# A two-layer encoder with routed experts: the first work item reordered, its row request later, and the last item's closing work divided between VectorE and GpSimd

## The chip, the core and the metric

The kernel runs on one core of a Trainium2 chip. Its time is the device time of one execution in microseconds (us), taken as the median of several runs; less is better. The engines are named as the profile names them: PE is TensorE's matmuls and PEld its weight loads, DVE is VectorE, ACT is ScalarE, POOL is GpSimd, and SP is SyncE, whose queue here only issues DMAs. A "q" behind a name (SPq, ACTq) marks that engine's DMA issues.

## The reference, cut to what matters

Two batches of 256 rows of 1024 numbers pass through two layers. A layer is a token mixer (attention, pooling and convolution, gated and merged), a layer norm, a channel mixer and another layer norm. The channel mixer of the second layer is the part that this change is about: a router picks two of eight experts for each row, and each expert is a gated two-stage product.

```python
def swiglu(x, w_g, w_u, w_d):
    return (jax.nn.silu(x @ w_g) * (x @ w_u)) @ w_d

def moe_swiglu(x, w_router, b_router, w_g, w_u, w_d):
    logits = (x @ w_router).astype(jnp.float32) + b_router.astype(jnp.float32)
    top_v, top_i = lax.top_k(logits, TOP_K)
    top_w = jax.nn.softmax(top_v, axis=-1)
    ...
    for e in range(N_EXPERTS):
        y = y + combine[..., e:e + 1] * swiglu(x, w_g[e], w_u[e], w_d[e])
    return y

        x = layer_norm(ALPHA * x + f, p['ln2_g'][l], p['ln2_b'][l])
```

Here the model width is 1024, an expert's hidden width 1408, and everything is float32.

## The kernel before

All 512 rows lie in SBUF as `X`, four tiles of 128 rows by 1024 (`X[:, tt, :]`). The kernel first works through both token mixers and the dense channel mixer, to about 1037 us of the span. Then comes the router and, from 1056 us, the experts.

**Items.** The rows of one expert are cut into work items of up to 128 rows. The routing tables place each row twice in an array `item_rows` in HBM: eight indirect DMAs on POOL's queue (L1484) scatter `X` there, and each counts on the semaphore `scattered`. An item takes its 128 rows from that array into the tile `rows` (`load_rows` on ACT's queue, L798), multiplies them with the expert's weights, and stores the result to `item_results`. There are ten items before the last here; item 0 has its rows from a selection on PE, not from `item_rows`, so that it need not wait for the scatter. Item `j` asks for the rows of item `j + 1`.

**Pieces.** An expert's weights come in 17 pieces of 0.75 or 1 MB, in a fixed order on SP's queue (L515). Eleven pieces belong to the first stage (two to each of the hidden blocks 0 to 4, one to block 5), six to the second. Fifteen are kept in a ring `eraw` of six slots and are multiplied as a sum of a high and a low part, so each goes through three engines: ACT copies the high part (`e_split`, L786), DVE subtracts it to get the low part (`e_low`, L1164), and PE multiplies (L1845 to L1847). SP requests the next piece for a slot as soon as DVE is through with what was in it. DVE's `e_low(o)` and ACT's `e_split(o)` run four pieces ahead of PE (`ESPL`): the loop step `p` of an item handles piece `p + 4`.

**Hidden blocks.** When PE has finished both pieces of a block `b`, ACT takes a tanh (`hidden_tanh`, L825, tile `eb`), DVE makes the gated product (`hidden_rows`, L1269 and L1273, tiles `eb` and `eh`), PE transposes it (L1813, after the next piece), and ACT and DVE write its high and low part (`hidden_high`, L832, `hidden_low`, L1278). Each engine runs its instructions strictly in the order written, so an instruction that waits holds up all behind it on that engine.

**The last item.** It runs apart from the loop. Meanwhile the results of the earlier items are gathered back: POOL issues eight indirect gathers (L1494) into three buffers in turn (`rows`, `xg`, `yrows`), and DVE adds each to `X` with its weight (`add_rest(g)`, L1340, two for each tile). Gather `g` may start when `add_rest(g - 3)` is done. `last_slots` is nine small operations of DVE that make the index lists of the last item's rows (`sidx`, L1287 to L1296).

**The closing layer norm.** ACT normalizes tiles 0 and 1 (L918); DVE then multiplies by the scale and adds the bias of both (`affine_out`, L1379 and L1380), and works out tiles 3 and 2 whole (`scale_rows`, L1365 to L1367). SP stores each tile when it is ready (L568). Last, DVE adds the last item's own rows to their base (L1397), normalizes them, and POOL scatters them into the outputs (L1506), after all of SP's stores have landed.

Of the kernel before, what the change touches and what calls it, by code (L numbers as in the profile page):

```python
# [30 lines left out]
ALU = mybir.AluOpType  # L31
# [115 lines left out]
def build_trunk(nc, x0, x1, dense_w, expert_gu, expert_dn, consts, slots, vecs, mix, lnrow, wr, br, xd, yd, y0, y1):  # L147
    ctx = ExitStack()
    with ctx:
        def sem(name):  # L150
            return ctx.enter_context(nc.semaphore(name))
# [205 lines left out]
        ff_th, ff_h, ff_hi, ff_lo = sem("ff_th"), sem("ff_h"), sem("ff_hi"), sem("ff_lo")  # L357
        xt_full_a, xt_full_b = sem("xt_full_a"), sem("xt_full_b")
# [110 lines left out]
        def _(sp):  # L469
# [92 lines left out]
            for tt in (0, 1, 3, 2):  # L562
                if tt >= 2:
                    sp.wait_ge(out_pool, TT - tt)
                else:
                    sp.wait_ge(y_ready, tt + 1)
                dst = (y0, y1)[tt // 2]
                sp.dma_start(dst[0, (tt % 2) * P:(tt % 2 + 1) * P, :], X[:, tt, :]).then_inc(out_done, 16)  # L568
# [4 lines left out]
        def _(act):  # L573
# [297 lines left out]
            with act.Fori(0, final) as j:  # L871
                for p in range(N_GUP):
                    if p % 2 == 1 or p == 10:
                        hidden_tanh(p // 2, j)
                    if p == 6:
                        act.wait_ge(scattered, 16 * 2 * TT)
                        load_rows(j + 1)
                    if p % 2 == 0 and p >= 2:
                        if p < 10:
                            hidden_high(p // 2 - 1, j)  # L880
                    e_split(p + ESPL, j)
# [44 lines left out]
        def _(dve):  # L926
# [370 lines left out]

            def item(j, begun=2):

                for p in range(N_GUP):  # L1300
# [4 lines left out]
                    e_low(p + ESPL, j)  # L1305
# [16 lines left out]
            dve.wait_ge(rt_e, 1)  # L1322
            step(V.tensor_scalar(etmp[:, 2, :], etmp[:, 1, :], 1.0, None, ALU.add))
            step(V.reciprocal(mixk[:, 0, :], etmp[:, 2, :]))
            step(V.tensor_tensor(mixk[:, 1, :], etmp[:, 1, :], mixk[:, 0, :], ALU.mult))
# [17 lines left out]
            for p in range(N_GUP):  # L1343
                if p % 2 == 1 or p == 10:
                    hidden_rows(p // 2, final)
                if p + ESPL <= N_SPLIT_LAST:
                    e_low(p + ESPL, final)
                if p == 6:
                    last_slots()
                if p >= 5:  # L1350
                    add_rest(p - 5)
            add_rest(6)
# [35 lines left out]
            affine_out(0)  # L1388
# [17 lines left out]
        def _(pool):  # L1406
# [92 lines left out]
            for tt in range(TT):  # L1499
                pool.wait_ge(z_stored[tt], 16)  # L1500
            pool.indirect_dma_start(out=ybuf[2], out_offset=None, in_=xd,
                                    in_offset=bass.IndirectOffsetOnAxis(ap=sidx[:, 0:1], axis=0)).then_inc(base_in, 16)
            pool.wait_ge(last_ready, 1)
# [474 lines left out]
```

## Time and profile before

| | us |
|---|---|
| median of 3 runs | 1628.71 (1627.12 to 1630.69) |
| the profiled execution | 1630.92 |
| its span, first to last instruction | 1629.1 |
| PE busy | 1584.0 (97% of the span) |
| DVE busy | 1141.4 (70%) |
| ACT busy | 792.5 (49%) |
| POOL busy | 180.9 (11%) |

The profiled execution took 1630.92 us, 1.8 more than its span and 2.2 more than the median of the runs. A busy PE is not PE at its peak: its share counts matmuls at either clock. The profile gives the granted clock of TensorE as a share of 2.4 GHz, 1.00 or 0.50. A row of the timeline has the start, the duration, the engine, the line, the operation with its tiles and shapes, the count, and in brackets how long the engine had idled and what ended that.

### The profile page before, as it was taken

How to read it: one execution, taken by the hardware profiler on the slowest of the kernel's cores; microseconds unless marked ns; L12 is line 12 of the kernel's file. 1: busy time of each engine (PE TensorE's matmuls, PEld its weight loads, DVE VectorE, ACT ScalarE, POOL GpSimd, SP SyncE). 2: the span in 40 equal slices, each digit the busy share in tenths (PEclk: the TensorE clock that was granted, in tenths of full speed). 3: DMA queues.
4: the chain of work that ended last, by engine and by line, in shares of the span. 5: the costliest groups of instructions: out<-in, count | busy, mean ns of one | idle time of the engine just before them, and what ended most of it. 6: DMA issues, size and time to landing. Idle time of an engine off the chain costs nothing.

```text
span 1629.1 us, 20003 instructions
## 1 busy us (share of the span) xinstructions
PE 1584.0 (97%) x7315; PEld 1262.1 (77%) x7315; DVE 1141.4 (70%) x1335; ACT 792.5 (49%) x1083; POOL 180.9 (11%) x114
## 2 busy tenths in 40 slices
PE   8999999999999999999999999889999999999995
PEld 7877778888888888887777788667777777777773
DVE  6888836585343423278888576789988887888876
ACT  5344442253222322153444432667777777777762
POOL 0410004233000000003200043230000000000031
PEclk9999999999999999999999999999999999999998
DMA  5222222315444232212212235199999999999994
GB/s 212 78 91 78 77 92 103 104 65 199 160 188 164 91 129 91 103 66 91 90 66 78 78 117 203 56 376 394 367 393 368 368 375 400 360 367 373 368 402 187
DMA packets 133521, 324.52 MB, mean 199 GB/s; under 512 B 8188, under 2 KB 19836, under 8 KB 132944
## 3 DMA queue, kind: packets, MB, share of 16 engines
q1 hardware_dynamic: 124432, 290.27, 48.5%
q0 software_dynamic: 5872, 21.84, 3.3%
q10 hardware_dynamic: 3152, 11.54, 1.7%
q8 instruction: 42, 0.69, 0.2%
q14 instruction: 23, 0.19, 0.0%
HBM read 297.06 MB, written 27.26 MB: 199 GB/s over the span
## 4 chain that ended last, share of the span: by engine, by line
PE 91%; DVE 3%; DMA 2%; issue 1%; POOL 1%; ACT 1%; ACTq 0%; SPq 0%; DVEq 0%; POOLq 0%
PE bank L1535 15%; PE bank L1537 15%; PE bank L1536 15%; PE bank L1845 8%; PE bank L1847 8%; PE bank L1846 8%; PE bank L1574 4%; PE bank L1575 4%; PE bank L1573 4%; PE bank L1853 3%; PE bank L1813 1%; PE bank L1647 1%; PE bank L1660 1%; POOL item_rows L1484 1%; PE bank L1632 1%
## 5 line engine op out<-in xcount | busy, mean ns | idle before, releaser
L934 DVE TENSOR_TENSOR wlo<-raw,whi 128x1024 fp32r<-128x1024 f32 x170 | 239.8, 1414 | 206.8 <-ACT whi L583 206.4
L1535 PE MATMUL bank<-xth,whi 128*128 128x512 f32 (+1 forms) x976 | 381.3, 391 | 1.6 <-DVE wlo L934 1.6
L1536 PE MATMUL bank<-xtl,whi 128*128 128x512 f32 (+1 forms) x976 | 370.5, 380 | 0.0
L1537 PE MATMUL bank<-xth,wlo 128*128 128x512 f32 (+1 forms) x976 | 370.2, 379 | 0.0
L1164 DVE TENSOR_TENSOR ewlo<-eraw,ewhi 128x2048 fp32r<-128x2048 f32 x129 | 295.3, 2290 | 65.9 <-ACT ewhi L786 65.9
L786 ACT ACTIVATE ewhi<-eraw 128x2048 fp32r<-128x2048 f32 x129 | 246.4, 1912 | 43.0 <-PE bank L1847 43.0
L583 ACT ACTIVATE whi<-raw 128x1024 fp32r<-128x1024 f32 x170 | 178.6, 1051 | 136.7 <-PE bank L1575 123.8
L1535 PEld LDWEIGHTS bank<-xth,whi 128*128 128x128 f32 x976 | 183.9, 188 | 50.4 <-issue 8.5
L1536 PEld LDWEIGHTS bank<-xtl,whi 128*128 128x128 f32 x976 | 184.0, 188 | 36.8 <-issue 3.8
L1537 PEld LDWEIGHTS bank<-xth,wlo 128*128 128x128 f32 x976 | 183.8, 188 | 35.3
L1845 PE MATMUL bank<-ewhi,xgh 128*128 128x512 f32 (+1 forms) x440 | 169.6, 385 | 0.6 <-DVE xgl L1245 0.6
L1847 PE MATMUL bank<-ewhi,xgl 128*128 128x512 f32 (+1 forms) x440 | 163.6, 372 | 0.0
L1846 PE MATMUL bank<-ewlo,xgh 128*128 128x512 f32 (+1 forms) x440 | 163.4, 371 | 0.0
L1845 PEld LDWEIGHTS bank<-ewhi,xgh 128*128 128x128 f32 x440 | 84.1, 191 | 16.4 <-DVE ewlo L1164 1.9
L1846 PEld LDWEIGHTS bank<-ewlo,xgh 128*128 128x128 f32 x440 | 84.0, 191 | 15.7 <-issue 2.2
L1847 PEld LDWEIGHTS bank<-ewhi,xgl 128*128 128x128 f32 x440 | 83.7, 190 | 14.5
L643 ACT ACTIVATE gates<-bank,hvec 128x512 f32<-128x512 f32 x48 | 33.0, 687 | 126.4 <-PE bank L1537 126.4
L1022 DVE SCALAR_TENSOR_TENSOR cv<-hpad,vec,cv 128x512 f32<-128x512 f32 x120 | 89.9, 750 | 3.1
L1164 DVE TENSOR_TENSOR ewx<-eraw,ewx 128x2048 fp32r<-128x2048 f32 x32 | 73.1, 2285 | 0.0
L1575 PE MATMUL bank<-whi,hl 128*128 128x512 f32 x176 | 68.5, 389 | 0.0
L1573 PE MATMUL bank<-whi,hh 128*128 128x512 f32 x176 | 68.5, 389 | 0.0
L1574 PE MATMUL bank<-wlo,hh 128*128 128x512 f32 x176 | 68.5, 389 | 0.0
(300 smaller groups left out, 2376.1 us busy)
## 6 DMA issues: line engine op xcount, KB each, us to landing
eraw<-expert_gu SPq DMA_DIRECT2D x121, 1024.0 KB, 8.1
raw<-dense_w SPq DMA_DIRECT2D x170, 512.0 KB, 3.5
eraw<-expert_dn SPq DMA_DIRECT2D x44, 1024.0 KB, 9.7
eplain<-expert_dn SPq DMA_DIRECT2D x22, 768.0 KB, 10.9
item_rows<-zero POOLq DMA_DIRECT2D x8, 1024.0 KB, 4.6
rows<-item_rows ACTq DMA_DIRECT2D x10, 512.0 KB, 6.0
item_results<-yrows ACTq DMA_DIRECT2D x10, 512.0 KB, 6.8
lngb<-lnrow SPq DMA_DIRECT2D x3, 1024.0 KB, 5.5
```

Of the source, the lines that this page charges most:

```text
L583: nc.scalar.activation(whi[:, g % SPL, :], raw[:, g % RAW, :], ACT.Copy).then_inc(hi_done, 1)
L786: nc.scalar.activation(parts(o)[0][:, 0:n], raw_slot(o)[:, 0:n], ACT.Copy).then_inc(e_hi, 1)
L934: V.tensor_tensor(wlo[:, g % SPL, :], raw[:, g % RAW, :], whi[:, g % SPL, :], ALU.subtract).then_inc(lo_done, 1)
L1164: V.tensor_tensor(lo[:, 0:n], raw_slot(o)[:, 0:n], hi[:, 0:n], ALU.subtract).then_inc(e_lo, 1)
L1535: mm(out, wh, xh, start=first, stop=False)
L1536: mm(out, wh, xl, start=False, stop=False)
L1537: return mm(out, wl, xh, start=False, stop=last)
L1573: mm(out, ah[:, k, t], wh, start=(k == 0), stop=False)
L1574: mm(out, ah[:, k, t], wl, start=False, stop=False)
L1845: mm(out, ah[:, k, :], wh, start=(k == 0), stop=False)
L1846: mm(out, ah[:, k, :], wl, start=False, stop=False)
L1847: ins = mm(out, al[:, k, :], wh, start=False, stop=(k == last - 1))
```

## The change

In the first item, DVE's three small operations that make the mixing weights (`mixk`) move from ahead of the item to behind its loop over pieces, and `e_low(4)` moves from ahead of `hidden_rows(0)` to behind it. In every item but the last, ACT asks for the next item's rows at step 8 in place of step 6, with the wait for the scatter that stands ahead of it. In the last item DVE takes `add_rest(0)` ahead of `e_low(9)`, `hidden_rows(3)` and `add_rest(1)` ahead of `e_low(10)`, and `last_slots` only ahead of the last two sums. At the end, POOL does the scale and bias of tile 0, with a semaphore of its own (`y_first`), and SP stores tile 1 ahead of tile 0.

```diff
-            for tt in (0, 1, 3, 2):
+            for tt in (1, 0, 3, 2):
                 if tt >= 2:
                     sp.wait_ge(out_pool, TT - tt)
+                elif tt == 1:
+                    sp.wait_ge(y_ready, 1)
                 else:
-                    sp.wait_ge(y_ready, tt + 1)
+                    sp.wait_ge(y_first, 1)
...
-                    if p == 6:
+                    if p == 8:
                         act.wait_ge(scattered, 16 * 2 * TT)
                         load_rows(j + 1)
...
+            def mix_weights():
+
+                dve.wait_ge(rt_e, 1)
+                step(V.tensor_scalar(etmp[:, 2, :], etmp[:, 1, :], 1.0, None, ALU.add))
+                step(V.reciprocal(mixk[:, 0, :], etmp[:, 2, :]))
+                step(V.tensor_tensor(mixk[:, 1, :], etmp[:, 1, :], mixk[:, 0, :], ALU.mult))
...
             def item(j, begun=2):
...
-                    e_low(p + ESPL, j)
+                    if begun > 0 or p > 0:
+                        if begun == 0 and p == 1:
+                            e_low(ESPL, j)
+                        e_low(p + ESPL, j)
+                if begun == 0:
+                    mix_weights()
...
             for p in range(N_GUP):
                 if p % 2 == 1 or p == 10:
                     hidden_rows(p // 2, final)
-                if p + ESPL <= N_SPLIT_LAST:
+                if p == 5:
+                    add_rest(0)
+                if p < 6:
                     e_low(p + ESPL, final)
-                if p == 6:
-                    last_slots()
-                if p >= 5:
+                if p == 7:
+                    add_rest(1)
+                    e_low(N_SPLIT_LAST, final)
+                    add_rest(2)
+                if p >= 8:
                     add_rest(p - 5)
+            last_slots()
             add_rest(6)
             add_rest(7)
...
-            affine_out(0)
             affine_out(1)
...
+            pool.wait_ge(in_ln3, 16)
+            pool.wait_ge(out_norm, 1)
+            step(G.tensor_tensor(X[:, 0, :], X[:, 0, :], lngb[:, 0, :], ALU.mult))
+            G.tensor_tensor(X[:, 0, :], X[:, 0, :], lngb[:, 1, :], ALU.add).then_inc(y_first, 1)
             pool.wait_ge(last_ready, 1)
```

In the order of DVE at the start of the first item, the rows on `ewx` and `ewlo` are `e_low`, those on `eb` and `eh` are `hidden_rows(0)`. Before:

```order
L1164 TENSOR_TENSOR ewx<-eraw,ewx 128x2048
L1323 TENSOR_SCALAR etmp<-etmp 128x4
L1324 RECIPROCAL mixk<-etmp 128x4
L1325 TENSOR_TENSOR mixk<-etmp,mixk 128x4
L1164 TENSOR_TENSOR ewlo<-eraw,ewhi 128x2048
L1269 SCALAR_TENSOR_TENSOR eb<-eb,bank 128x256
L1273 SCALAR_TENSOR_TENSOR eh<-eb,bank 128x256
L1164 TENSOR_TENSOR ewlo<-eraw,ewhi 128x2048
```

The same place of DVE in the changed kernel:

```order
L1167 TENSOR_TENSOR ewx<-eraw,ewx 128x2048
L1272 SCALAR_TENSOR_TENSOR eb<-eb,bank 128x256
L1276 SCALAR_TENSOR_TENSOR eh<-eb,bank 128x256
L1167 TENSOR_TENSOR ewlo<-eraw,ewhi 128x2048 x2
L1281 TENSOR_TENSOR htl<-bank,hth 128x256
```

`hidden_rows(0)` now follows `e_low(3)` at once, with `e_low(4)` and `e_low(5)` together behind it.

In the order of DVE in the last item, L1340 is `add_rest`, and the rows on `mslot`, `skip` and `sidx` are `last_slots`. Before, from `e_low(10)` on; the two rows that follow are `hidden_rows(3)`:

```order
L1164 TENSOR_TENSOR ewlo<-eraw,ewhi 128x2048
L1287 COPY mslot<-bank 128x4
L1289 TENSOR_SCALAR skip<-mslot 128x1
L1290 TENSOR_SCALAR skip<-mslot 128x1
L1291 TENSOR_TENSOR skip<-skip,mslot 128x1
L1292 TENSOR_TENSOR skip<-skip 128x1
L1293 TENSOR_SCALAR skip<-skip 128x1
L1294 TENSOR_TENSOR skip<-skip 128x1
L1295 CAST sidx<-mslot 128x1
L1296 CAST sidx<-skip 128x2
L1340 SCALAR_TENSOR_TENSOR X<-xg_109,wrest,X 128x1024
L1267 REGISTER_ALU
```

The changed kernel there, from `add_rest(0)` (L1351 now) on:

```order
L1351 SCALAR_TENSOR_TENSOR X<-rows,wrest,X 128x1024
L1165 REGISTER_ALU
L1167 TENSOR_TENSOR ewlo<-eraw,ewhi 128x2048
L1270 REGISTER_ALU
L1272 SCALAR_TENSOR_TENSOR eb<-eb,bank 128x256
L1276 SCALAR_TENSOR_TENSOR eh<-eb,bank 128x256
L1351 SCALAR_TENSOR_TENSOR X<-xg_109,wrest,X 128x1024
L1165 REGISTER_ALU
L1167 TENSOR_TENSOR ewlo<-eraw,ewhi 128x2048
L1351 SCALAR_TENSOR_TENSOR X<-yrows,wrest,X 128x1024
```

`hidden_rows(3)` and `add_rest(1)` now stand ahead of `e_low(10)`, and the nine small rows are gone from between.

At the end, L1395 and L1396 are the two operations of `affine_out` on DVE in the changed kernel, where before there were four rows (L1379 and L1380, twice); L1381 begins `scale_rows`:

```order
L1389 RECIPROCAL rstd<-rstd 128x1
L1390 TENSOR_TENSOR nmr<-mom,rstd 128x1
L1395 TENSOR_TENSOR X<-X,lngb 128x1024
L1396 TENSOR_TENSOR X<-X,lngb 128x1024
L1381 RECIPROCAL rstd<-rstd 128x1
L1382 SCALAR_TENSOR_TENSOR X<-X,mv,lngb 128x1024
```

The other two are on POOL, between the gather of the last item's base rows (L1516) and the last scatters (L1525):

```order
L1509 DMA rows<-item_results,gidx 128x1024
L1509 DMA xg_109<-item_results,gidx 128x1024
L1516 DMA yrows<-item_rows,sidx 128x1024
L1520 TENSOR_TENSOR X<-X,lngb 128x1024
L1521 TENSOR_TENSOR X<-X,lngb 128x1024
L1525 DMA y<-yrows,sidx 256x1024 x2
```

So one tile's scale and bias has moved from DVE to POOL, beside the other tile's on DVE.

## Rows read from the trace of the kernel before

**Rows 1.** The page's fourth part, the chain that ended last, by engine.

```profile
PE 91%; DVE 3%; DMA 2%; issue 1%; POOL 1%; ACT 1%; ACTq 0%; SPq 0%; DVEq 0%; POOLq 0%
```

**Rows 2.** Windows: stretch, its length, busy us of each engine, PE clock, DMA share.

```profile
core 0: us, PE busy (x) PEld busy (x) DVE busy (x) ACT busy (x) POOL busy (x), PEclk, DMA share, GB/s
...
1066.00:1084.00 18.00, 17.00 (x76) 13.59 (x77) 14.70 (x15) 10.23 (x10) 8.88 (x4) 1.00 1.04 414
1084.00:1100.00 16.00, 12.69 (x59) 10.45 (x59) 12.69 (x12) 9.82 (x11) 0.00 (x0) 0.79 0.98 370
...
1199.70:1248.80 49.10, 49.10 (x225) 38.28 (x224) 40.63 (x33) 36.74 (x39) 0.00 (x0) 1.00 0.99 374
```

**Rows 3.** Timeline of PE in item 0: the transposes of hidden blocks 0, 3, 5.

```profile
1067.00 0.44 PE L1813 MATMUL bank<-cst,eh 128*128 128x128 f32 x2 [2.01 <-DVE eh L1273]
...
1087.98 0.68 PE L1813 MATMUL bank<-cst,eh 128*128 128x128 f32 x2 [3.31 <-DVE eh L1273]
...
1099.40 0.27 PE L1813 MATMUL bank<-cst,eh 128*128 128x128 f32 x1
```

**Rows 4.** Timeline of DVE in item 0.

```profile
1063.26 0.17 DVE L1323 TENSOR_SCALAR etmp<-etmp 128x4 f32<-128x4 f32 x1
...
1066.08 0.41 DVE L1269 SCALAR_TENSOR_TENSOR eb<-eb,bank 128x256 f32<-128x256 f32 x1
...
1095.99 2.29 DVE L1164 TENSOR_TENSOR ewlo<-eraw,ewhi 128x2048 fp32r<-128x2048 f32 x1 [0.93 <-ACT ewhi L786]
1098.20 0.28 DVE L1269 SCALAR_TENSOR_TENSOR eb<-eb,bank 128x128 f32<-128x128 f32 x1
```

**Rows 5.** Timeline of ACT in item 0: after the scatter's wait, and `e_split(13)`.

```profile
1082.55 0.38 ACT L832 ACTIVATE hth<-bank 128x256 fp32r<-128x256 f32 x1 [4.29 <-DMA item_rows<-X,ridx]
...
1094.06 1.91 ACT L786 ACTIVATE ewhi<-eraw 128x2048 fp32r<-128x2048 f32 x1
```

**Rows 6.** Line L515, window 1077 to 1080: SP's request for item 0's weights 13.

```profile
L515 SPq DMA_DIRECT2D eraw<-expert_dn x1: 4168/4168/4168, 1076.6 to 1076.6; - x1
...
DMA to landing us min/median/max: 16.5/16.5/16.5
```

**Rows 7.** Timeline of ACT and DVE in the last item.

```profile
1579.68 0.39 ACT L825 ACTIVATE eb<-bank 128x256 f32<-128x256 f32 x1 [0.56 <-PE bank L1847]
...
1579.71 2.29 DVE L1164 TENSOR_TENSOR ewlo<-eraw,ewhi 128x2048 fp32r<-128x2048 f32 x1
...
1583.13 1.28 DVE L1340 SCALAR_TENSOR_TENSOR X<-xg,wrest,X 128x1024 f32<-128x1024 f32 x1
...
1592.40 1.29 DVE L1340 SCALAR_TENSOR_TENSOR X<-xg,wrest,X 128x1024 f32<-128x1024 f32 x1 [1.12 <-DMA xg<-item_results,gidx]
```

**Rows 8.** Timeline of POOL in the last item: gathers 3, 4 and 7.

```profile
1580.07 2.74 POOL L1494 DMA_INDIRECT rows<-item_results,gidx  x1 [3.64 <-DVE X L1340]
1584.68 0.93 POOL L1494 DMA_INDIRECT xg<-item_results,gidx  x1 [1.88 <-DVE X L1340]
...
1593.96 0.94 POOL L1494 DMA_INDIRECT xg<-item_results,gidx  x1 [2.98 <-DVE X L1340]
```

**Rows 9.** Timelines of ACT, DVE and PE in the closing work.

```profile
1603.56 2.37 ACT L918 ACTIVATE X<-X,nmr,rstd 128x1024 f32<-128x1024 f32 x2 [4.87 <-DVE nmr L1374]
...
1604.83 1.23 DVE L1379 TENSOR_TENSOR X<-X,lngb 128x1024 f32<-128x1024 f32 x1 [0.97 <-ACT X L918]
...
1609.63 0.16 DVE L1365 RECIPROCAL rstd<-rstd 128x1 f32<-128x1 f32 x1
...
1615.06 1.40 DVE L1397 SCALAR_TENSOR_TENSOR yrows<-bank,mslot,yrows 128x512 f32<-128x512 f32 x2
...
1609.31 2.74 PE L1837 MATMUL bank<-eplain,hlast 128*128 128x512 f32 x6
```

**Rows 10.** Timelines of POOL and DVE in layer 0, both at work on SBUF.

```profile
350.50 2.40 POOL L1429 TENSOR_TENSOR X<-X,lngb 128x1024 f32<-128x1024 f32 x1 [52.19 <-DVE xtl L952]
352.99 3.27 POOL L1430 TENSOR_TENSOR X<-X,lngb 128x1024 f32<-128x1024 f32 x1
...
350.55 3.44 DVE L934 TENSOR_TENSOR wlo<-raw,whi 128x1024 fp32r<-128x1024 f32 x1 [0.19 <-ACT whi L583]
```

More of the change, by code:

```diff
@@ L357, in build_trunk @@
         ff_th, ff_h, ff_hi, ff_lo = sem("ff_th"), sem("ff_h"), sem("ff_hi"), sem("ff_lo")
+        y_first = sem("y_first")
         xt_full_a, xt_full_b = sem("xt_full_a"), sem("xt_full_b")
@@ L1321, in _ @@
             e_low(3, 0)
[L1322 to L1325, printed above, removed]
             item(0, 0)
```

## The prediction, written before the changed kernel ran

> **What bounds the kernel now.** I read the chain of waits first, then windows by stretch, then the engines' timelines where PE waits. PE is 91% of the chain [rows 1], and in a middle item it never waits: 49.10 us busy of 49.10 [rows 2]. There the order of the other engines is worth nothing, and asking for the rows two steps later costs nothing unless they come late. So only three places can move the time: item 0, the last item, and the closing layer norm. In item 0 PE waits twice for DVE's `eh`, 2.01 and 3.31 us [rows 3]. After the first wait the granted clock stays at 2.4 GHz; after the second it falls to 1.2 GHz for part of the stretch (mean 0.79) [rows 2]. The second wait begins on ACT, which stands 4.29 us before the scatter's landing [rows 5]. At the end PE is no longer the bound: its last matmuls run from 1609.31 to 1612.05, and DVE adds their result only at 1615.06 [rows 9]. DVE sets the end, so time that PE wins inside the last item is hidden there.
>
> The profiled execution is 1630.92 us; the sum is made against it and carried over to the median, 1628.71.
>
> **Item 0: order and request.** Today DVE makes three small operations from 1063.26, then `e_low(4)`, and begins `hidden_rows(0)` at 1066.08 [rows 4]. In the new order that begins 2.8 us sooner, so the wait of 2.01 goes. What is held up for it is `e_low(4)`, by the 0.8 us of the two operations; PE wants it two pieces later, so that is free. The mixing weights go behind the loop, ahead of work that DVE does while PE multiplies, 0.6 us, also free. The request at step 8 lets ACT go through steps 6 and 7 without the scatter, which lands at 1082.5 at the latest [rows 5]. That takes the 3.31 us away, and the fall of the clock with it: 16 us at 0.79 are up to 3.4 us. If all of it stayed won, it would be 2.0 + 3.3 + 3.4 = 8.7 us, the far end of the range.
>
> What is late next is the load of the weights. From 1066 to 1084 the DMA engines are busy all of the time (share 1.04), to 1100 nearly (0.98) [rows 2]. SP's request for weights 13 itself stood 4.17 us in a full queue, and the data landed 16.5 us after 1076.6, at 1093.1 [rows 6]. The bytes ahead of it, scatter, weights and the next rows, are the same in the new order, so this landing stays. Behind it stands a fixed chain: ACT's `e_split(13)`, now begun at 1094.06 [rows 5], then `e_low(13)` at 1095.99, then `hidden_rows(5)` at 1098.20 with two operations of 0.28 [rows 4], 4.1 + 0.7 us in all, since DVE takes `e_low(13)` first. From 1093.1 this gives 1097.9 for the transposes of block 5, which now run at 1099.40 [rows 3]. **So item 0 wins 1.5 us, not 8.7**; PE's time saved earlier comes back as waits for blocks 3 to 5. Behind those transposes PE has all it needs, and the 1.5 us go through the middle items unchanged. The near end is nothing: ACT then still waits, for other data. I take 1.5, since the chain is made of rows; the load's landing is the one part that I hold fixed.
>
> **The last item.** The end here hangs on the gathers: `add_rest(1)` at 1583.13, gather 4 from 1584.68, its landing and `add_rest(4)` at 1592.40 [rows 7], gather 7 at 1593.96 [rows 8], and the two last sums. In the new order `hidden_rows(3)` needs ACT's tanh, which ends at 1580.07 [rows 7]; with 0.8 us for it `add_rest(1)` begins at 1580.9, 2.2 us sooner, and gather 4 may be issued at 1582.4. But `e_low(10)` now runs right behind, to 1584.4, and an indirect DMA is held up by such an operation: gather 3 took 2.74 us and not the 0.93 of gather 4, and ended 0.8 us after the `e_low` that ran from 1579.71 to 1582.00 [rows 7, 8]. So gather 4 is through at 1585.2, against 1585.6: 0.4 us sooner. Gather 3, ahead of it, goes out some 1.9 us earlier, so its data wait less for others. I take 0.9 us, between 0.4 and the 2.2 that the sum itself moves, nearer to the row with the hold-up. PE's wait in this item goes too, but PE has 3.0 us to spare at the end [rows 9]. `last_slots`, moved, lies while DVE waits for gather 6, and its user, the base gather, comes after all sums: free.
>
> The Trainium skill says otherwise of this hold-up: SBUF — State Buffer, section "Who interferes with whom", infers that a `tensor_tensor` takes only the read side of the port that VectorE and GpSimd share, and descriptor generation only the write side. By it gather 4 would be out at 1583.4 and this term would be 2.2 us; the trace disagrees, with the 2.74 us above.
>
> **The closing layer norm.** Now DVE runs four operations from 1604.83 (1.23 each) and begins tile 3 at 1609.63 [rows 9]. Two of them go, 2.4 us. But tile 1 is normalized only half of ACT's 2.37 us later, at 1606.0, so DVE idles: without anything else it would begin tile 3 at 1608.4, 1.2 us sooner. POOL now works beside it, and a place earlier in the program shows what that does [rows 10]: DVE's `TENSOR_TENSOR` of the same 128x1024 took 3.44 us in place of 1.23, ending 1.1 us after POOL's operation of 2.40 did, and POOL's next took 3.27, ending 2.3 us after DVE's. They take turns. Here POOL begins at about 1604.9 and ends its product at 1607.3; DVE's product ends at 1608.4, POOL's sum at 1610.7, DVE's sum at 1611.8, and tile 3 begins a little before that is out, at 1611.6: **2.0 us later than now**. The lower end is the 1.2 won if they did not meet. If POOL came later, its second operation would meet tile 3's and cost a further 0.9. SP's new order of stores and the last scatter's wait for them have time: the stores all go out ahead of DVE's work on the last rows.
>
> **Sum.** -1.5 - 0.9 + 2.0 = -0.4 us: 1630.5 for the profiled execution, 1628.3 on the median.
>
> **Rivals.** *All of item 0's waits go.* If weights 13 land with PE's need and not with the queue, the sum is -8.7 - 0.9 + 2.0 = -7.6, 1621.1. For it: the loads of a ring slot are asked for by DVE, which is ahead; against it: the share of 1.04 and the full queue. Chance 0.08.
>
> *POOL and DVE do not meet.* Then the last term is -1.2 and the sum -3.6: 1625.1. For it: DVE idles while POOL starts; against it: the same shapes earlier [rows 10]. Chance 0.11.
>
> *Descriptors are not held up.* If POOL makes gather 4's descriptors beside `e_low(10)`, the gathers win 2.2 and the sum is -1.7: 1627.0. Against it stands gather 3 [rows 8]. Chance 0.05. (This is what the rule of the Trainium skill named above would give.)
>
> *The clock falls in item 0 all the same, more than once.* PE's waits are spread over blocks 3 to 5 in place of one. A wait of 2.01 us left the clock at 2.4 GHz, one of 3.31 was followed by 1.2 GHz [rows 2, 3]. I expect waits of about 1.4, 1.9 and 2.5; where one grows to the 3.31 it decides. A fall beneath the transposes of block 5 would not be hidden by the load any more: +3.4, and the sum +3.0, 1631.7, slower than before. Chance 0.07.
>
> *The request at step 8 still waits for the scatter*, because ACT, freed, arrives there sooner than the landing. Then item 0 wins nothing and the sum is +1.1: 1629.8. Against it: weights 11, which ACT must split first, land behind the scatter. Chance 0.07.
>
> **How the numbers follow.** My forecast has 0.62. The range reaches from the case without contention to just under the fall of the clock, 1625.0 to 1631.0; left out are the first rival and the fourth and part of the spread, under 0.2. A difference under 0.2% (3.3 us) is about what a measurement of this kernel cannot tell from no change. Faster by more: the first rival and over half of the second, 0.15. Slower by more: part of the fourth, 0.05. The rest, 0.80, is within.
>
> **What would show it.** In the changed trace: block 0's transposes at about 1065 without a wait; no wait of ACT on the scatter; waits of PE for `eh` at blocks 3 to 5, and block 5's transposes near 1097.9; `e_split(13)` beginning as weights 13 land; gather 4 of over 2 us; the two products and sums of the closing norm at two to three times 1.23 us on DVE; tile 3 begun 2 us later, counted from ACT's normalization of tile 0. I am wrong if block 5 is transposed before 1096, or if DVE's two operations there take 1.2 us each.

## The result: 0.2% slower

The changed kernel takes 1632.37 us (median of 12 runs, 1631.15 to 1634.29), the kernel before 1629.47 (12 runs beside it). The ratio is 1.0019, 95% interval 1.0012 to 1.0026: about 3 us slower. Applied to the 1628.71 of the prediction, that is 1631.8. The forecast was 1628.3 in a range of 1625.0 to 1631.0: the sign of the forecast was wrong, and the time lies above the range. The fourth rival had put it at 1631.7; that this fits so well is in part luck, since its price was twice too high and another of its terms was missing (see below).

**Profile after.** The profiled execution has a span of 1632.5 us against 1629.1. The chain of waits, by engine, beside [rows 1]:

```profile
PE 90%; DMA 4%; DVE 3%; issue 1%; ACT 1%; POOL 0%; DVEq 0%; SPq 0%; ACTq 0%; POOLq 0%
```

DMA has grown from 2% to 4% of the chain. In item 0 the chain now follows two loads of weights (12.60 and 15.71 us) where it followed the scatter (8.46), and at the end it follows three gathers where it followed two. The places are found by cutting both traces at the same instructions. Four rows of the kernel before are needed beside those shown earlier: item 0's first matmul, the transposes of the next rows some 45 us later, block 0's transposes in the last item, and the last of the eight sums (PE, then DVE):

```profile
1056.54 0.49 PE L1845 MATMUL bank<-ewhi,xgh 128*128 128x512 f32 x1 [0.62 <-DVE xgl L1245]
...
1102.27 1.04 PE L1769 MATMUL bank<-cst,rows 128*128 128x128 f32 x8
...
1564.85 0.38 PE L1813 MATMUL bank<-cst,eh 128*128 128x128 f32 x2
...
1598.99 1.28 DVE L1340 SCALAR_TENSOR_TENSOR X<-xg,wrest,X 128x1024 f32<-128x1024 f32 x1 [0.27 <-DMA xg<-item_results,gidx]
```

| stretch | before | after | difference |
|---|---|---|---|
| to item 0's first matmul | 1056.54 | 1056.73 | +0.19 |
| from there to the transposes of the next rows | 45.73 | 45.90 | +0.17 |
| to block 0's transposes in the last item | 462.58 | 462.61 | +0.03 |
| to the last sum, `add_rest(7)` | 34.14 | 35.21 | +1.07 |
| to tile 3 (the reciprocal) | 10.64 | 12.59 | +1.95 |
| from there to the end of the last scatter | 14.74 | 14.74 | 0.00 |

The sum is 3.4, the difference of the spans. The forecast had -1.5 for item 0, -0.9 for the gathers and +2.0 for the closing norm. The last term is right; the other two gains are missing.

**Item 0.** Timeline of PE: the first matmul, the transposes of blocks 0, 1, 3 and 5, the next rows, and block 0 in the last item.

```profile
1056.73 0.49 PE L1864 MATMUL bank<-ewhi,xgh 128*128 128x512 f32 x1 [0.63 <-DVE xgl L1248]
...
1065.02 0.38 PE L1832 MATMUL bank<-cst,eh 128*128 128x128 f32 x2
1072.09 0.44 PE L1832 MATMUL bank<-cst,eh 128*128 128x128 f32 x2 [1.22 <-DVE eh L1276]
...
1085.99 0.43 PE L1832 MATMUL bank<-cst,eh 128*128 128x128 f32 x2 [2.08 <-DVE eh L1276]
...
1098.08 0.32 PE L1832 MATMUL bank<-cst,eh 128*128 128x128 f32 x1 [2.89 <-DVE eh L1276]
1102.63 1.04 PE L1788 MATMUL bank<-cst,rows 128*128 128x128 f32 x8
...
1565.24 0.38 PE L1832 MATMUL bank<-cst,eh 128*128 128x128 f32 x2
```

The wait of [rows 3] is gone from block 0 and smaller at block 3, one of 1.22 us has come at block 1, and block 5 is transposed 41.35 us after the first matmul, where it was 42.86. That is the 1.5 us. But from block 5 to the next rows it took 2.87 us and now takes 4.55. Windows, the stretch behind block 5 (columns as in [rows 2]):

```profile
1098.90:1102.40 3.50, 3.50 (x11) 2.67 (x10) 3.36 (x6) 0.00 (x0) 0.00 (x0) 0.51 0.95 322
```

The granted clock is 1.2 GHz there, after the wait of 2.89 us: 1.7 us lost. What PE waited for is seen on ACT (and its queue) and DVE:

```profile
1083.88 0.39 ACTq L801 DMA_DIRECT2D rows<-item_rows  x1
...
1093.19 1.92 ACT L789 ACTIVATE ewhi<-eraw 128x2048 fp32r<-128x2048 f32 x1 [3.50 <-DMA eraw<-expert_dn]
...
1095.14 2.29 DVE L1167 TENSOR_TENSOR ewlo<-eraw,ewhi 128x2048 fp32r<-128x2048 f32 x1 [3.38 <-ACT ewhi L789]
1097.35 0.28 DVE L1272 SCALAR_TENSOR_TENSOR eb<-eb,bank 128x128 f32<-128x128 f32 x1
```

The request for the next rows waits for no scatter any more, and `e_split(13)` begins as weights 13 land, at 1093.19 (1093.1 in [rows 6]).

**The last item.** POOL's gathers 4 and 7, and DVE's last sum:

```profile
1582.83 2.75 POOL L1509 DMA_INDIRECT xg<-item_results,gidx  x1 [1.49 <-DVE X L1351]
...
1593.13 0.94 POOL L1509 DMA_INDIRECT xg<-item_results,gidx  x1 [2.08 <-DVE X L1351]
...
1600.45 1.28 DVE L1351 SCALAR_TENSOR_TENSOR X<-xg,wrest,X 128x1024 f32<-128x1024 f32 x1 [1.74 <-DMA xg<-item_results,gidx]
```

Gather 7 goes out 0.8 us sooner than in [rows 8] (1.2 when counted from block 0 of the item), and its sum begins 1.5 us later.

**The closing norm.** ACT, POOL and DVE:

```profile
1605.02 2.37 ACT L921 ACTIVATE X<-X,nmr,rstd 128x1024 f32<-128x1024 f32 x2 [6.67 <-DVE nmr L1390]
...
1606.41 2.35 POOL L1520 TENSOR_TENSOR X<-X,lngb 128x1024 f32<-128x1024 f32 x1 [0.34 <-ACT X L921]
1608.83 3.20 POOL L1521 TENSOR_TENSOR X<-X,lngb 128x1024 f32<-128x1024 f32 x1
...
1607.42 2.42 DVE L1395 TENSOR_TENSOR X<-X,lngb 128x1024 f32<-128x1024 f32 x1 [2.10 <-ACT X L921]
1609.87 3.25 DVE L1396 TENSOR_TENSOR X<-X,lngb 128x1024 f32<-128x1024 f32 x1
1613.04 0.15 DVE L1381 RECIPROCAL rstd<-rstd 128x1 f32<-128x1 f32 x1
```

DVE's two operations take 2.42 and 3.25 us in place of 1.23 [rows 9]; each ends about 1.1 us after one of POOL's.

### The profile page after: what moved, and what is told of

Read it like the earlier page. It is cut to its first block, busy times and chain, and to the rows that moved or that the text cites. A ratio compares the mean times of both kernels' runs of the same rounds, so it can differ in the third digit from the quotient of the medians.

```text
span 1632.5 us, 20003 instructions
## 1 busy us (share of the span) xinstructions
PE 1582.3 (97%) x7315; PEld 1260.9 (77%) x7315; DVE 1141.0 (70%) x1333; ACT 793.0 (49%) x1083; POOL 187.2 (11%) x116
## 4 chain that ended last, share of the span: by engine, by line
PE 90%; DMA 4%; DVE 3%; issue 1%; ACT 1%; POOL 0%; DVEq 0%; SPq 0%; ACTq 0%; POOLq 0%
PE bank L1554 15%; PE bank L1555 15%; PE bank L1556 15%; PE bank L1864 8%; PE bank L1866 8%; PE bank L1865 8%; PE bank L1593 4%; PE bank L1592 4%; PE bank L1594 4%; PE bank L1872 3%; PE bank L1666 1%; PE bank L1832 1%; PE bank L1679 1%; DMA xg<-item_results,gidx 1%; DMA eraw<-expert_dn 1%
## 5 line engine op out<-in xcount | busy, mean ns | idle before, releaser
L1486 POOL TENSOR_TENSOR mrg<-mrg 128x512 f32<-128x512 f32 x16 | 27.8, 1740 | 361.0 <-DVE mrg L1125 361.0
```

## Experiments

The runs are grouped by question. The times are medians, each with the ratio to the kernel before, run beside it, and its 95% interval; 0.001 in a ratio is 1.6 us, so most intervals are 1.5 us wide to either side. "Item 0" is the time from its first matmul to the transposes of the next rows in the profiled execution.

| run | us | before | ratio | item 0 |
|---|---|---|---|---|
| changed kernel | 1632.37 | 1629.47 | 1.0019 (1.0012 to 1.0026) | 45.90 |
| tail_only | 1631.43 | 1629.38 | 1.0011 (1.0002 to 1.0020) | 45.06 |
| item0_only | 1630.54 | 1629.38 | 1.0007 (0.9998 to 1.0016) | 46.02 |
| last_only | 1629.92 | 1629.38 | 1.0002 (0.9993 to 1.0011) | 44.10 |
| tail_undone | 1630.09 | 1629.38 | 1.0004 (0.9995 to 1.0013) | 45.89 |
| pool_left_out | 1628.17 | 1629.24 | 0.9992 (0.9983 to 1.0002) | 43.10 |
| tail_stt | 1631.22 | 1629.95 | 1.0006 (0.9997 to 1.0016) | 45.09 |
| request_only | 1630.37 | 1629.24 | 1.0007 (0.9998 to 1.0016) | 45.55 |
| order0_only | 1630.15 | 1629.24 | 1.0001 (0.9992 to 1.0011) | 45.29 |
| item0_w13 | 1627.72 | 1629.24 | 0.9996 (0.9987 to 1.0005) | 42.02 |
| clock_kept | 1630.20 | 1629.95 | 1.0001 (0.9992 to 1.0010) | 45.71 |
| w13_kept | 1627.86 | 1629.95 | 0.9989 (0.9980 to 0.9998) | 42.31 |
| last_no_z | 1627.24 | 1629.95 | 0.9985 (0.9976 to 0.9994) | 43.31 |
| kept_both | 1629.46 | 1629.91 | 0.9999 (0.9990 to 1.0008) | 44.47 |
| before_kept | 1629.48 | 1629.91 | 1.0002 (0.9993 to 1.0011) | 44.46 |
| before_w13_kept | 1628.47 | 1629.91 | 0.9995 (0.9986 to 1.0004) | 43.80 |
| best | 1627.42 | 1628.99 | 0.9989 (0.9980 to 0.9998) | 43.06 |
| best_last | 1626.20 | 1628.99 | 0.9981 (0.9972 to 0.9990) | 42.64 |

### Which part costs the time

The parts of the diff shown above, one at a time on the kernel before, and the changed kernel without the closing norm's part (`affine_out(0)` back on DVE, POOL's two operations out).

> The kernel before with the closing norm's change alone: GpSimd scales and biases tile 0 beside VectorE's tile 1. Theory A (the two engines take turns at SBUF): VectorE's two operations on tile 1 take over 2.4 us each and the time is 2.0 us above the kernel before. Rival B (they don't meet, and the loss of the changed kernel comes from elsewhere): 1.2 us each, and 1.2 us below the kernel before.

> The kernel before with item 0's new order and the request at step 8 alone. Forecast's term: 1.5 us below the kernel before. Rival, by the trace of the changed kernel: block 5 is transposed 1.5 us sooner, but the 2.9 us wait in front of it is followed by 3.4 us at 1.2 GHz, 2 us lost, so 0 to 0.5 us above the kernel before.

> The kernel before with the last item's new order on VectorE alone. Forecast's term: 0.9 us below the kernel before. Rival (the DMA engines are busy without a gap until the last gather, so it lands with the bytes ahead of it and not with its issue): within 0.3 us of it, or up to 1 us above if the late landing of gather 7 in the changed kernel is not chance; then gather 7 takes 7 us to land here too, and not 5.

> The changed kernel with tile 0 given back to VectorE; item 0 and the last item stay changed. By the forecast's terms, -1.5 and -0.9: 2.4 us below the kernel before. By the trace of the changed kernel, where item 0 won nothing (the clock fell behind block 5's transposes) and the last gather landed late: 0 to 1.3 us above it. If the closing norm is not what cost the time: as slow as the changed kernel, 2.9 us above.

By the ratios the parts cost 1.8, 1.1 and 0.3 us (tail_only, item0_only, last_only), 3.2 together, against 3.1 for the whole; that fits, but only the first is clear of zero. Without the closing norm's part 0.7 remain, with an interval of -0.8 to 2.1. So the closing norm is theory A, as forecast. The other two show no gain: the interval of item 0's part, -0.3 to 2.6, excludes the forecast -1.5, and that of the last item's, -1.1 to 1.8, does not exclude -0.9 by itself; the traces below decide there. From the last sum to the subtraction of tile 3 it is 12.79 us in tail_only and 10.82 or 10.83 in each of the others.

### Why the closing norm costs 2 us

pool_left_out is tail_only without POOL's two operations (tile 0 then lacks its scale and bias), with the signal to SP kept; tail_stt changes the form of DVE's operations.

```diff
-            step(G.tensor_tensor(X[:, 0, :], X[:, 0, :], lngb[:, 0, :], ALU.mult))
-            G.tensor_tensor(X[:, 0, :], X[:, 0, :], lngb[:, 1, :], ALU.add).then_inc(y_first, 1)
+            pool.sem_inc(y_first, 1)
```

```diff
-                fin(V.tensor_tensor(X[:, tt, :], X[:, tt, :], gain, ALU.mult))
+                fin(V.scalar_tensor_tensor(X[:, tt, :], X[:, tt, :], 1.0, gain, ALU.mult, ALU.mult))
```

(The sum is changed alike.)

> The kernel before with the closing norm's change alone, but GpSimd's two operations are left out: tile 0 gets neither scale nor bias. Theory (the 2 us are the two engines taking turns at SBUF): VectorE's two operations on tile 1 take 1.2 us each and the time is 1.2 us below the kernel before, 3.2 us below the closing norm's change. Rival (the order of stores, or VectorE's later start, costs the time): 0.8 us above the kernel before, or more.

> The closing norm's change alone, with VectorE's two operations on tile 1 written as scalar_tensor_tensor with a factor of 1.0 in place of tensor_tensor, the same inputs and the same result. If taking turns with GpSimd belongs to operations that read two inputs from SBUF, whatever their name: 2.4 and 3.3 us again, 2 us above the kernel before. If it belongs to tensor_tensor: 1.28 us each, and 1.2 us below the kernel before.

DVE in pool_left_out, tile 1 and the first operation of tile 3:

```profile
1603.23 1.23 DVE L1382 TENSOR_TENSOR X<-X,lngb 128x1024 f32<-128x1024 f32 x1 [2.17 <-ACT X L921]
1604.49 1.22 DVE L1383 TENSOR_TENSOR X<-X,lngb 128x1024 f32<-128x1024 f32 x1
1605.83 1.28 DVE L1369 SCALAR_TENSOR_TENSOR X<-X,mv,lngb 128x1024 f32<-128x1024 f32 x1
```

DVE in tail_stt, tile 1:

```profile
1605.44 2.42 DVE L1382 SCALAR_TENSOR_TENSOR X<-X,lngb 128x1024 f32<-128x1024 f32 x1 [2.10 <-ACT X L921]
1607.90 3.25 DVE L1383 SCALAR_TENSOR_TENSOR X<-X,lngb 128x1024 f32<-128x1024 f32 x1
```

With POOL idle the same two operations take 1.23 us, and tile 3 follows the last sum, at 1596.27, 9.56 us later, against 10.83 in the kernel before: the 1.2 us of the second rival are there as soon as there is nothing to meet. With POOL at work, the other form takes as long as the first. So the name of the operation does not decide it. Both forms read two inputs from SBUF; no run here has the same operation with one of them elsewhere. The Trainium skill (SBUF — State Buffer, "Who interferes with whom") has this rule, that a VectorE instruction with two SBUF inputs contends with a GpSimd instruction that reads SBUF, and the trace agrees, with the 2.42 and 3.25 us.

### Item 0: which of its two edits, and what the load does

request_only is the one digit of ACT's step; order0_only is DVE's order without it; item0_w13 is both, with one more edit on SP, which asks for piece 14 (weights 13) ahead of piece 13 (weights that are multiplied unsplit, after the next rows).

```diff
-            for p in range(NPC):
+            for p in [*range(13), 14, 13, 15, 16]:
                 slot_free(p, 0)
                 expert_piece(0, p)
```

> The kernel before with the request for the next rows at step 8, and VectorE's order as it was. Theory (item 0's end is set by the load of weights 13, and what the clock does behind it decides): the 2.0 us in front of block 0 stay, so less is left to wait for block 5, about 1 us, too little for the clock to fall; the next rows are transposed 44.1 to 44.4 us after item 0's first matmul (45.7 before, 45.9 in the changed kernel) and the time is 1.5 us below the kernel before. Rival (each wait that goes is won): 5 us below. Rival (the request is worth nothing): the same time.

> The kernel before with VectorE's new order at the head of item 0, and the request at step 6 as it was. Theory: ACT still waits for the scatter, now in front of a PE that is 2 us further, so block 3 waits some 4 to 5 us, the clock falls behind it and not behind block 5, and the next rows are transposed about 45 us after item 0's first matmul, as before: within 0.7 us of the kernel before. Rival (the 2 us in front of block 0 are won and stay): 2 us below.

> Item 0's new order and the request at step 8, and SP asks for weights 13 ahead of the unsplit weights that are used 5 us later, in item 0 alone. Theory (weights 13 set the transposes of block 5, and the long wait there lets the clock fall): they land some 2 us sooner, block 5 is transposed about 39.3 us after item 0's first matmul and not 41.4, the clock does not fall there, and item 0 ends 3 to 3.5 us sooner; the time is 2 to 3 us below the kernel before, unless item 1 waits for its weights in turn. Rival (the clock falls all the same): 0 to 1 us below. Rival (weights 13 are not what block 5 waits for): no difference from the item 0 change alone, 1.1 us above.

request_only missed its expectation: the wait of 2.0 us for block 0 stays, the clock falls behind it, and then block 5 waits 2.23 us for weights 13 and the clock falls again, 14 slow matmuls in all. order0_only went as expected: the fall is behind block 3, after a wait of 3.77 us. In the timeline of item0_w13, PE's first matmul, blocks 3 and 5, the next rows, and ACT's `e_split(13)`:

```profile
1055.38 0.49 PE L1853 MATMUL bank<-ewhi,xgh 128*128 128x512 f32 x1 [0.62 <-DVE xgl L1245]
...
1085.52 0.43 PE L1821 MATMUL bank<-cst,eh 128*128 128x128 f32 x2 [2.93 <-DVE eh L1273]
...
1094.53 0.27 PE L1821 MATMUL bank<-cst,eh 128*128 128x128 f32 x1
1097.40 1.03 PE L1777 MATMUL bank<-cst,rows 128*128 128x128 f32 x8
...
1089.22 1.92 ACT L786 ACTIVATE ewhi<-eraw 128x2048 fp32r<-128x2048 f32 x1
```

Block 5 is transposed at 39.15 us after the first matmul without a wait, the clock doesn't fall, and item 0 ends 4.0 us sooner than with item0_only. So weights 13 were what block 5 waited for. Of this 0.7 us are lost in item 1 (the stretch to the last item is 463.3 us, not 462.6). The timed gain is smaller than the 2 to 3 us expected, 0.7 by the ratio, and the interval includes no gain: 7 of 11 runs stand at 1627.2 to 1627.8, 4 at 1629.0 to 1630.8.

### Is it the clock?

In these runs TensorE multiplies a tile into a PSUM bank, free at that time, where it otherwise waits; nothing reads the result. Item 0 is written out ahead of the loop for that.

```diff
+                    for _ in range(fill.get(b, 0)):
+                        mm(bank[B_XG[0]][:, :], xgh[:, 0, :], xgh[:, 0:4, :], start=True, stop=True)
...
-            with pe.Fori(0, final) as j:
+            item(0, True, {5: 9})
+            with pe.Fori(1, final) as j:
```

The number of such multiplications ahead of each block is, in clock_kept, `{5: 9}`, in w13_kept `{3: 8}`, in kept_both `{1: 4, 3: 9, 5: 7}`, in before_kept and before_w13_kept `{0: 7, 3: 12}`.

> Item 0's change alone, and TensorE multiplies 9 times into an unused PSUM bank (2.0 us at 2.4 GHz, result never read) where it waited 2.0 to 2.9 us for block 5. Theory (the clock's fall behind that wait is what takes the 1.5 us back): block 5 is transposed at the same 41.4 us after item 0's first matmul, the granted clock stays at 2.4 GHz behind it, the next rows are transposed at 44.2 and not 45.9, and the time is about 1.7 us below item 0's change alone, 0.5 us below the kernel before. Rival (the clock answers to the waits ahead of it, not to this one, or the loads of the next pieces hold PE as well): the next rows at 45.9 and the time 1.1 us above the kernel before.

> Weights 13 first, as in the run on that, and 8 such multiplications (1.8 us) where TensorE waits 2.9 us for block 3. In the timed runs of weights 13 first, 7 of 11 stood at 1627.2 to 1627.8 us and 4 at 1629.0 to 1630.8. Theory (in the four the clock fell behind the wait for block 3): all stand at 1627 to 1628, 2 us below the kernel before. Rival (they differ for another reason): still two groups, 1 us below in the mean.

> Item 0's change alone, with multiplications into an unused PSUM bank in all three waits of TensorE in item 0: 4 for block 1, 9 for block 3, 7 for block 5 (0.9, 2.0, 1.6 us at 2.4 GHz). With 9 in front of block 5 alone, the clock fell behind block 3 instead. Theory (a fall in item 0, wherever it comes, takes back what the new order wins): no fall in item 0, block 5 at 41.4 us after the item's first matmul as weights 13 allow, the next rows at 44.3, and the time is 1.5 us below the kernel before, the forecast's term. Rival (item 0's change costs 1 us for another reason): still 1 us above the kernel before.

> The kernel before, old order and old request, with such multiplications in its two waits: 7 for block 0, 12 for block 3 (1.6, 2.7 us). Theory (weights 13 set block 5 in either order, and the clock decides the rest): without a fall block 5 is transposed at 41.1 to 41.5 us here too, the next rows at 44.0 to 44.3, and the time is 1.5 us below the kernel before, the same as the run with the new order: the order itself is worth nothing. Rival (the new order is worth something once the clock holds): 1 us or more slower than that run.

> The run before, with weights 13 asked for ahead of the unsplit weights in item 0: the old order with this load order. Theory: the load was the bound in both orders, so with weights 13 some 2 us sooner the new order is worth something: here the wait for the scatter holds block 3 to 31.4 us, block 5 comes at about 40.3, the next rows at 43.2, 1 us behind the new order with the same loads (42.0 to 42.3); the time is 1.5 to 2 us below the kernel before, that of the new order was 2.2. Rival (the loads of item 1 take back what lies below 44): the same 2.2 us below.

clock_kept settled nothing. PE: block 3, one of the matmuls behind it, the nine, and block 5:

```profile
1085.45 0.44 PE L1823 MATMUL bank<-cst,eh 128*128 128x128 f32 x2 [2.96 <-DVE eh L1273]
...
1087.30 0.63 PE L1855 MATMUL bank<-ewhi,xgh 128*128 128x512 f32 x1
...
1095.91 2.21 PE L1816 MATMUL bank<-xgh 128*128 128x512 f32 x9
1097.96 0.27 PE L1823 MATMUL bank<-cst,eh 128*128 128x128 f32 x1
```

Here the clock fell behind block 3 already (0.63 us a matmul, 0.39 at 2.4 GHz), ahead of the nine, which were then in the way: block 5 came at 42.86. In the next two runs all of the long waits are filled. In the new order (kept_both), PE's first matmul, block 5 and the next rows:

```profile
1056.60 0.47 PE L1855 MATMUL bank<-ewhi,xgh 128*128 128x512 f32 x1 [0.32 <-DVE xgl L1245]
...
1098.12 0.33 PE L1823 MATMUL bank<-cst,eh 128*128 128x128 f32 x1 [0.67 <-DVE eh L1273]
1101.07 1.03 PE L1777 MATMUL bank<-cst,rows 128*128 128x128 f32 x8
```

In the old order (before_kept), the same three:

```profile
1056.58 0.47 PE L1847 MATMUL bank<-ewhi,xgh 128*128 128x512 f32 x1 [0.33 <-DVE xgl L1245]
...
1098.09 0.33 PE L1815 MATMUL bank<-cst,eh 128*128 128x128 f32 x1 [0.69 <-DVE eh L1273]
1101.04 1.03 PE L1769 MATMUL bank<-cst,rows 128*128 128x128 f32 x8
```

The window of kept_both over item 0:

```profile
1060.00:1102.00 42.00, 40.26 (x195) 32.55 (x194) 35.61 (x33) 25.39 (x25) 13.72 (x6) 1.00 1.01 386
```

The window of before_kept over it:

```profile
1060.00:1102.00 42.00, 39.91 (x194) 32.26 (x193) 36.23 (x34) 25.29 (x25) 14.60 (x6) 1.00 1.01 385
```

The clock stays at 2.4 GHz, and old and new order end item 0 at the same 44.5 us, with block 5 at 41.5 in both: the load sets it, and the order is worth nothing. But by the ratios both take as long as the kernel before (0.2 us less and 0.3 more), and not the 1.5 us less that was expected of each. The expectation had taken 45.7 us, item 0 in the one profile of before, for its usual length. Six profiles of kernels with the old order and the old request, and no multiplications, say otherwise: 45.73 (before), 45.06 and 45.09 (tail_only, tail_stt) with the fall behind block 3; 44.10, 43.10 and 43.31 (last_only, pool_left_out, last_no_z) with the fall behind block 0; 44.4 in the mean. The three profiles with new order and request, and no multiplications or changed loads (the changed kernel, tail_undone, item0_only), have 45.90, 45.89 and 46.02, each with the fall behind block 5. The difference of the means, 1.5 us, fits what item0_only costs (1.1 by its ratio, -0.3 to 2.6).

The fall behind block 0 costs nothing. pool_left_out, whose item 0 is that of the kernel before: PE's first matmul, blocks 0 and 5, and the next rows:

```profile
1056.24 0.49 PE L1850 MATMUL bank<-ewhi,xgh 128*128 128x512 f32 x1 [0.72 <-DVE xgl L1248]
...
1066.61 0.44 PE L1818 MATMUL bank<-cst,eh 128*128 128x128 f32 x2 [1.92 <-DVE eh L1276]
...
1096.37 0.33 PE L1818 MATMUL bank<-cst,eh 128*128 128x128 f32 x1
1099.34 1.03 PE L1774 MATMUL bank<-cst,rows 128*128 128x128 f32 x8
```

Its window behind block 0, at a clock of 1.2 GHz:

```profile
1067.80:1070.60 2.80, 2.80 (x8) 2.14 (x7) 2.59 (x3) 1.46 (x1) 2.50 (x2) 0.50 1.04 411
```

PE is late at blocks 1 and 2, so it waits less at block 3 (1.59 us) and not at all at block 5. Time lost that early is time that it would have waited; time lost behind the load is lost. A fall behind block 3 lies between: in the kernel before, tail_only and tail_stt block 5 then comes without a wait at 42.2 to 42.9, later than the 41.5 that the load allows, and item 0 takes 0.6 to 1.3 us more than the 44.5 with the clock held. In pool_left_out `e_split(13)` also begins at 35.2 us after the first matmul and not at 36.5; why the load is sooner there stays open.

w13_kept, with weights 13 sooner and block 3's wait filled, has no upper group left (1626.2 to 1628.8) and is 1.8 us faster than the kernel before (0.3 to 3.3). That the clock fell in the four upper runs of item0_w13 is not shown, since only a lower one was profiled. With weights 13 first the order seems to count: before_w13_kept, the old order, ends item 0 at 43.80, and the three profiles with the new order and the same filled wait (w13_kept, and best and best_last below) at 42.31 to 43.06. By the ratios its time is 1.0 us behind w13_kept, which is within their intervals.

### The last item, and a faster kernel

last_no_z is last_only without the stores of three tiles' sums (1.5 MB; they are read back only as the base of the last item's own rows, which those rows then lack). best is w13_kept with two of these stores, 1 MB, moved behind the sixth sum; best_last is best with the new order of the last item.

```diff
-                sp.wait_ge(y_added, 2 * tt + 2)
+                sp.wait_ge(y_added, max(2 * tt + 2, 6))
                 sp.dma_start(xd[tt * P:(tt + 1) * P], X[:, tt, :]).then_inc(z_stored[tt], 16)
```

> The last item's new order alone, and the stores of three of the four tiles' sums to DRAM (1.5 MB, read back only for the last item's own rows) are left out. Theory (gather 7 lands with the bytes ahead of it, since the DMA engines are busy without a gap): its sum begins at 32.5 us or less after the transposes of the last item's block 1, where it began at 34.1 to 35.2 in all runs so far, and the time is 1.5 to 3 us below the kernel before. Rival (the chain of sums and descriptors sets the landing): 34.2 us again, and the time within 0.5 us of the kernel before.

> Weights 13 first with 8 multiplications in the wait for block 3, and in the last item SP stores the sums of tiles 0 and 1 to DRAM only once six sums are made (it stored them after two and four), so that their 1 MB doesn't stand ahead of the last gathers. Last item and closing norm as in the kernel before. Theory (gather 7 lands with the bytes ahead of it; 1.5 MB fewer gave 2.5 us): half of that, about 1.2 us, beside the 2.2 of the same kernel without it: 3 to 3.5 us below the kernel before. Rival (the stores then stand beside gather 7 itself, or hold ACT's normalization): 2.2 us below or less.

> The same with the changed kernel's order of the last item on VectorE. Theory (that order issues gather 7 some 1.3 us sooner, which was worth nothing while the DMA engines had other bytes ahead of it): with those bytes gone it wins up to 1 us more, 3.5 to 4.5 us below the kernel before. Rival (the gathers wait for each other's bytes all the same): the same as without it.

(The times that the first expectation counts from are block 0's transposes in the last item, not block 1's.) That instruction and the last sum, in last_no_z:

```profile
1562.28 0.38 PE L1821 MATMUL bank<-cst,eh 128*128 128x128 f32 x2
...
1594.47 1.28 DVE L1343 SCALAR_TENSOR_TENSOR X<-xg,wrest,X 128x1024 f32<-128x1024 f32 x1 [0.51 <-DMA xg<-item_results,gidx]
```

In best_last, with gather 7 between them:

```profile
1561.73 0.38 PE L1828 MATMUL bank<-cst,eh 128*128 128x128 f32 x2
...
1589.62 0.94 POOL L1507 DMA_INDIRECT xg<-item_results,gidx  x1 [1.94 <-DVE X L1348]
...
1594.40 1.28 DVE L1348 SCALAR_TENSOR_TENSOR X<-xg,wrest,X 128x1024 f32<-128x1024 f32 x1 [0.76 <-DMA xg<-item_results,gidx]
```

Counted from that instruction, the last sum begins at 32.2 us without the stores and at 32.7 with the two stores moved, against 34.2 in last_only. In best, where gather 7 goes out 1.5 us later, it is 34.35. So the new order of the last item is worth 1.7 us in the profiles, 1.2 in the medians, as soon as the stores are out of the gathers' way, and no gain shows while they are in it. Moving the stores under the old order shows none either: best has the ratio of w13_kept, 0.9989, where 1.2 us more were expected. best_last is 0.19% faster than the kernel before (interval 0.10% to 0.28%; 3.1 us, where 3.5 to 4.5 were expected) and has the lowest median of all.

## Why the prediction was wrong, point by point

**What bounds the kernel** was right: the middle items passed the shift of item 0 through unchanged (462.58 and 462.61), and DVE sets the end.

**Item 0, the load.** Right, to 0.1 us: weights 13 land when they did, and block 5 is transposed 41.35 us after the first matmul (1097.9 was forecast, and the item began 0.19 later).

**Item 0, "-1.5".** This is the step that failed, in two ways. First, "the 1.5 us go through unchanged": behind a wait of 2.89 us the clock fell, and that cost 1.7 us behind the load. The fourth rival was this, with a sum of 1631.7, but it got a chance of 0.07, since I took the 3.31 us of [rows 3] as what decides. The length of one wait does not decide: waits of 2.05 (tail_undone), 2.23 (request_only) and 2.39 us (item0_only) for block 5 were followed by 1.2 GHz too, and waits of 2.72 (item0_only), 2.89 (tail_undone) and 2.93 us (item0_w13) for block 3 were not. The rival's price, 3.4 us, was twice too high. The waits that the rival expected, 1.4, 1.9 and 2.5 us, were near those that came, 1.22, 2.08 and 2.89 at blocks 1, 3 and 5. Second, the 1.5 us were counted from one execution in which item 0 took 45.73 us. The same code took 43.1 to 45.1 elsewhere, and with the clock held the two orders took the same: the place of the fall, and in the shortest a sooner load, made the difference. Against the mean, 44.4, there was nothing to win at 44.5, and the fall behind block 5 cost 1.5.

**The last item, "-0.9".** The part on descriptors was right: gather 4 took 2.75 us behind `e_low(10)` and was out at 1585.58 (1585.2 was forecast, and the item began 0.4 later). The rule that the Trainium skill infers (SBUF — State Buffer, "Who interferes with whom"), by which a `tensor_tensor` would not hold descriptors up, disagrees with the trace again, with the 2.75 us. What failed is the step from there to the end, "their data wait less for others". Gather 7 did go out 1.2 us sooner, but the DMA engines have no gap from 1575 to 1595, and it lands with the stores and loads ahead of it. The window of the changed kernel there, with a DMA share of 1.04 (it is 1.04 in the kernel before as well):

```profile
1575.00:1595.00 20.00, 17.91 (x81) 13.45 (x80) 14.93 (x17) 10.34 (x18) 10.11 (x6) 0.91 1.04 411
```

Taking 1.5 MB away shows that (last_no_z); the term measured 0.3 us above, with an interval of -1.1 to 1.8. In the profile of the changed kernel gather 7's sum begins 1.1 us later in the item than before. last_only has it within 0.1, tail_undone 1.0 later; but the old order, at 34.1 to 34.6 us in most profiles, also has 35.2 (before_kept) and 36.2 (clock_kept), so the spread of single executions is enough to explain it.

**The closing norm, "+2.0".** Right in mechanism and size: +1.95 or +1.96 us in every profile with the change, -1.27 with POOL's work out (1.2 was the rival's price).

**The range** ended at 1631.0 because a fall of the clock behind block 5 was held for unlikely. With the two failed terms at nothing the sum is +2.0, 1630.7, and inside it; with item 0's +1.1 it is not. Both signs of being wrong that the prediction named stayed away: block 5 came at 1098.08, and DVE's two operations took 2.42 and 3.25 us. None of its signs looked behind block 5.

## What to carry to other kernels

Before an order of instructions is improved, find the load that ends the stretch. While that transfer lands at the same time, waits ahead of it only move. A wait that moves to the last place ahead of the landing is the worst: here the clock fell behind it, and no later wait was left to take up the 1.7 us. Change first what is asked for first: here the order of two loads, and of stores behind gathers, made the same instruction orders pay that alone were worth nothing (0.2% in all, with the multiplications in the wait for block 3). A term that is counted from a single execution should be checked against how that stretch varies, above all where the clock falls in it.

## What the runs showed that was not expected

- The same wait of 1.9 to 2.0 us for block 0 was followed by 1.2 GHz in three of the six profiles of the old order and not in the other three, where the fall came behind block 3. Nine matmuls put into a later wait were seen together with a fall at an earlier one. What decides is not settled by these runs. What a fall cost depended on its place: nothing behind block 0, 0.6 to 1.3 us behind block 3, and 1.4 to 1.6 us behind block 5, each against the 44.5 us with the clock held.
- DVE's `scalar_tensor_tensor` on two SBUF inputs takes turns with POOL just as `tensor_tensor` does: 2.42 and 3.25 us, where it takes 1.28 alone.
- In item 0, a shift of 4.0 us (weights 13 first) lost only 0.7 us again in item 1, although the DMA share of the middle items is 0.99 [rows 2].
